# Gate columns last, the latent border reordered, gates as rows through memory, and the last unit tile by tile

**Trace summary.** One profiled execution on the slowest core, in us unless ns is written; L12 is line 12 of the kernel. 1 busy time (PEld: TensorE's weight loads), 2 busy tenths in 40 slices (PEclk: granted clock), 3 DMA queues, 4 the chain that ended last, 5 costly groups with the idle time before them and its releaser, 6 DMA issues.

```text
span 2188.0 us, 29739 instructions
## 1 busy us (share of the span) xinstructions
PE 2110.7 (96%) x9732; PEld 1746.1 (80%) x9732; DVE 1574.4 (72%) x2506; ACT 1097.3 (50%) x1683; POOL 11.6 (1%) x25
## 2 busy tenths in 40 slices
PE   7999999999999999979899999999999979999988
PEld 6888888888887878757788888888888868878867
DVE  5766777787879888857787778778765565556654
ACT  5444554445444444436544445454444365867742
POOL 0000000000000000000000000000000000000000
PEclk9999999999999999979999999999999989999999
DMA  7876678878766666647688777778744536433333
GB/s 294 293 281 252 239 276 320 301 283 289 264 254 235 228 256 227 222 166 259 232 296 297 289 296 298 278 293 285 301 185 173 192 125 240 173 131 139 136 134 134
DMA packets 93395, 523.34 MB, mean 239 GB/s; under 512 B 10337, under 2 KB 10593, under 8 KB 47489
## 3 DMA queue, kind: packets, MB, share of 16 engines
q1 hardware_dynamic: 90736, 509.60, 63.8%
q0 software_dynamic: 2032, 8.46, 1.1%
q10 hardware_dynamic: 544, 4.19, 0.5%
HBM read 518.01 MB, written 4.19 MB: 239 GB/s over the span
## 4 chain that ended last, share of the span: by engine, by line
PE 86%; DVE 5%; ACT 4%; issue 2%; DMA 2%; DVEq 0%; SPq 0%; ACTq 0%
PE bank L441 78%; PE bank L459 2%; DMA raw<-units 2%; DVE w_lo L1426 1%; PE bank L578 1%; ACT w_hi L847 1%; DVE ada_raw L1437 1%; PE bank L682 1%; PE bank L481 0%; PE bank L784 0%; PE bank L782 0%; PE bank L475 0%; PE bank L515 0%; DVE rbuf L1542 0%; PE bank L488 0%
## 5 line engine op out<-in xcount | busy, mean ns | idle before, releaser
L847 ACT ACTIVATE w_hi<-raw 128x1024 fp32r<-128x1024 f32 (+2 forms) x702 | 726.0, 1047 | 899.2 <-PE bank L441 665.8
L1426 DVE TENSOR_TENSOR w_lo<-raw,w_hi 128x1024 fp32r<-128x1024 f32 (+2 forms) x702 | 832.9, 1207 | 409.5 <-ACT w_hi L847 407.1
L441 PE MATMUL bank<-w_hi,xa_hi 128*128 128x512 f32 x1952 | 770.9, 395 | 5.6 <-DVE w_lo L1426 2.8
L441 PE MATMUL bank<-w_hi,xa_lo 128*128 128x512 f32 x1952 | 761.6, 390 | 0.0
L441 PE MATMUL bank<-w_lo,xa_hi 128*128 128x512 f32 x1952 | 761.2, 390 | 0.0
L441 PEld LDWEIGHTS bank<-w_hi,xa_hi 128*128 128x128 f32 x1952 | 367.7, 188 | 82.8 <-issue 6.1
L441 PEld LDWEIGHTS bank<-w_hi,xa_lo 128*128 128x128 f32 x1952 | 367.2, 188 | 77.6
L441 PEld LDWEIGHTS bank<-w_lo,xa_hi 128*128 128x128 f32 x1952 | 367.7, 188 | 74.6
L441 PE MATMUL bank<-w_hi,xb_hi 128*128 128x512 f32 (+2 forms) x864 | 336.9, 390 | 6.6 <-DVE rbuf L1563 3.6
L441 PE MATMUL bank<-w_hi,xb_lo 128*128 128x512 f32 (+2 forms) x864 | 330.2, 382 | 0.0
L441 PE MATMUL bank<-w_lo,xb_hi 128*128 128x512 f32 (+2 forms) x864 | 330.0, 382 | 0.0
(11 more groups left out here) (237 smaller groups left out, 1241.3 us busy)
## 6 DMA issues: line engine op xcount, KB each, us to landing
raw<-units SPq DMA_DIRECT2D x351, 1024.0 KB, 4.8
ada_raw<-ada_units SPq DMA_DIRECT2D x256, 512.0 KB, 5.5
rows<-ln_rows POOLq DMA_DIRECT2D x8, 512.0 KB, 3.8
res<-x SPq DMA_DIRECT2D x4, 512.0 KB, 7.6
held<-res ACTq DMA_DIRECT2D x1, 2048.0 KB, 11.9
rows<-norm_row POOLq DMA_DIRECT2D x2, 1024.0 KB, 6.2
res<-held ACTq DMA_DIRECT2D x1, 2048.0 KB, 7.8
out<-res SPq DMA_DIRECT2D x4, 512.0 KB, 7.5
```

The costliest lines, as they stand in the source:

```text
L441: last = pe.matmul(ps[t][:, 0:cols], l, r, start=c == 0 and k == 0, stop=c == CPU * units_of - 1 and k == 2)
L847: act.activation(half_of(w_hi, n0, i), half_of(raw, n0, i), ACT.Copy).then_inc(hi_done, 1)
L1426: dve.tensor_tensor(half_of(w_lo, n0, i), half_of(raw, n0, i), half_of(w_hi, n0, i), ALU.subtract)\
```

**Starting point.**

- median of 3 runs: 2192.15 us (2191.84 to 2194.24)
- profiled execution, its own time: 2189.68 us
- span of its profile: 2188.0 us
- TensorE (PE) busy: 2110.7 us, 96%
- VectorE (DVE) busy: 1574.4 us, 72%
- ScalarE (ACT) busy: 1097.3 us, 50%
- TensorE, share of the chain that ended last: 86%
- DMA: 523.34 MB, 239 GB/s over the span

**Reference program.**

```python
# first block, attention layer
hdn = rmsnorm(x, norm_b)
proj = hdn @ w_in_b                              # 2048 x (3*2048 + 2048)
q_all, gate = proj[..., :3*E_B], proj[..., 3*E_B:]
for g, (window, dilation) in enumerate(DILATED_PAIRS):
    o_g, lse_g = dilated_window_attention(apply_rope(q_all[:, :, g]), k_shared, v_shared, window, dilation)
merged = sum of softmax(lses)[g] * outs[g]
x = x + (merged * silu(gate)) @ w_out_b
x = rmsnorm(x, norm_f)

# second block
shift, scale, gate = split(silu(c) @ ada_w[0] + ada_b[0], 3)
x = x + gate * gmlp_mixer(rms_norm(x, norm_g[0]) * (1 + scale) + shift, ...)
h_kv = rms_norm(x, kv_norm_g) * (1 + kv_scale) + kv_shift
c_kv, k_r = split(h_kv @ w_dkv, [512])           # 2048 x 576
shift, scale, gate = split(silu(c) @ ada_w[1] + ada_b[1], 3)
h = rms_norm(x, norm_g[1]) * (1 + scale) + shift
c_q, z = split(h @ w_in, [512])
q = rms_norm(c_q, g_qa) @ w_uq
o = causal_block_attention(q_nope, q_rope, k_nope, k_rope, v)
x = x + gate * ((o * silu(z)) @ w_out)
```

**Change tried.** The columns of `in_b` now come in four sets of twelve units (three dilations of four heads) and then sixteen units of gate columns. The heads of a set are worked on in the next twelve units, and the last heads in the gate units. Unweighted outputs are held in `res` (`weighed`), and the gate multiplies them a block of four heads at a time. The rotation of queries is cut into smaller pieces, and ScalarE's and VectorE's head work stands between the two halves of a split. Loops over sets are written out, and modulation units follow a table of their own.

At the latent border the squares of the first three column blocks are taken inside `out_g`, the last block is added and squared tile by tile, `dkv`'s modulation of all groups comes ahead of `in_q`'s, which reads a copy of the turned rows, and `dkv` units load only their 288 columns. The gates are transposed once (16 x 128), stored to DRAM and read back as rows on all partitions. In `out_q` the last head's outputs are weighed and turned inside a unit, and the last unit runs all its chunks for tile 0 before tile 1, with one store for each tile.

```diff
-HEAD_STEPS = {2: [("scores", 0)], 5: [("turn", 0), ("scores", 1)], 6: [("weigh", 0)],
-              8: [("turn", 1), ("scores", 2)], 9: [("weigh", 1)], 11: [("turn", 2), ("scores", 3)],
-              12: [("weigh", 2)], 13: [("turn", 3)], 14: [("weigh", 3)]}
-TAIL_STEPS = {1: [("scores", 0)], 3: [("turn", 0), ("scores", 1)], 4: [("weigh", 0)],
-              5: [("turn", 1), ("scores", 2)],
-              6: [("weigh", 1), ("turn", 2), ("scores", 3), ("weigh", 2), ("turn", 3), ("weigh", 3)]}
+HEAD_STEPS = {2: [("scores", 0)], 4: [("turn", 0), ("scores", 1)], 5: [("weigh", 0)],
+              6: [("turn", 1), ("scores", 2)], 7: [("weigh", 1)], 8: [("turn", 2), ("scores", 3)],
+              9: [("weigh", 2)], 10: [("turn", 3)], 11: [("weigh", 3)]}
+SET_UNITS, GATE_UNITS = 12, 16
+ADA_STEPS = [{0: 1, 1: 1, 2: 1, 3: 1, 5: 1, 7: 1, 8: 1, 11: 1}] + 3 * [{1: 2, 2: 1, 3: 1, 8: 1, 10: 1, 11: 2}] + [{}]
...
# SyncE, dkv units
+            while n0 < UNIT0["in_q"]:
+                sp.wait_ge(lo_done, 2 * (n0 - 2) + 2)
+                dst, src = (a.rearrange("p (i n) -> p i n", i=2)[:, :, 0:CPU // 2 * width(n0)] for a in (raw[n0 % 2][:], units[n0]))
+                sp.dma_start(dst, src).then_inc(raw_in[n0 % 2], 16)
+                n0 += 1
...
# SyncE, the last store
+            for t in range(NT):
+                sp.wait_ge(res_ready if t else last_added, 8 + 4 if t else 2)
+                sp.dma_start(out[t * P:(t + 1) * P, 3 * NB:], res[:, t, 3 * NB:]).then_inc(stored, 16)
...
# GpSimd
+            def load_gates(i, k, free, value):
+                pool.wait_ge(small_free[k % 2], small_read(k))
+                pool.dma_start(gate_rows[i:i + 1].rearrange("u (c p) -> (u c) p", p=P), gate_cols[:]).then_inc(gate_out, 16)
+                pool.wait_ge(gate_out, 16 * (i + 1))
+                pool.wait_ge(free, value)
+                pool.dma_start(rows[:], gate_rows[i:i + 1].to_broadcast([P, D])).then_inc(gate_in, 16)
...
# TensorE, product(): order of the chunks and tiles of a unit
+                    order = [(cc, t) for cc in range(CPU) for t in range(NT)]
+                    if by_tile:
+                        order.sort(key=lambda ct: ct[1])
+                    for cc, t in order:
...
-            def spread(k0, d, ks=0, j=0):
-                bank = use(k0, ks, j)
-                pe.matmul(bank[:], ones, diag[d], start=True, stop=True).then_inc(small_done, 1)
+            def turn_gates(name):
+                at = MOD0[name]
+                pe.wait_ge(mod_ready, (at + KC) // 4)
+                pe.transpose(use(SMALL0[name])[0:KC, 0:P], mod[:, at:at + KC], ident).then_inc(small_done, 1)
...
+            for j in range(4):
+                for b in range(3):
+                    product("in_b", 3 * j + b, xa, then=lambda q: set_step(j, 4 * b + q),
+                            before=None if j or b else await_rows)
             for b in range(4):
-                product("in_b", b, xa, then=lambda q: set_step(4 * b + q, 0, False), before=None if b else await_rows)
...
+                product("in_b", 12 + b, xa, then=lambda q: set_step(4, 4 * b + q))
...
-                        ahead=None if b else (TURN0["xq"], side), split=lambda g: 8 + 2 * g + 1)
-
-            pe.wait_ge(rows_split, 8 + 16)
-            product("in_q", 0, xa)
+                        ahead=None if b else (TURN0["xq"], side), split=lambda g: 8 + g + 1)
+
+            product("in_q", 0, xa, first_group=0, split=lambda g: 16 + g + 1)
...
# TensorE, out_q
+            def last_output(q, cc):
+                if q == 2 and cc == 0:
+                    k = k0 + LATENT_USES["weigh", 3]
+                    weigh(use(k, 12, 3), k0 + LATENT_USES["turn", 3], 6 * 3, (4 * 3 + 3) * P)
+                if q == 2 and cc == 2:
+                    turn_outputs(3, g0 + 5, 3)
+            product("out_q", 1, xb, b0=OUT_BLOCKS[1], qs=range(3), n0=3, mid=last_output,
+                    then=lambda q: latent_step(3 + q, 3, 2) if q < 2 else None)
...
+            product("out_q", 3, xb, b0=OUT_BLOCKS[3], qs=range(3), n0=12)
+            product("out_q", 3, xb, b0=OUT_BLOCKS[3], qs=(3,), n0=15, by_tile=True)
...
# ScalarE, the latent border
+                    if half == 1 and b:
+                        act.wait_ge(res_ready, 4 + b)
+                        for t in range(NT):
+                            steps.did(act.activation(ubuf[:, t, :], res[:, t, (b - 1) * NB:b * NB], ACT.Square,
+                                                     accum_out=block_sums[:, t, b - 1:b]))
...
+            for g in range(8):
+                at = TURN0["xq"] + g
+                act.wait_ge(turned, at + 1)
+                modulated(turn_bank[at % 2], g, 1, "kvshift", g)
+                act.activation(turned_rows(g), turn_bank[at % 2][:], ACT.Copy).then_inc(turn_free[at % 2], 1)
+                if g in (3, 5):
+                    split_hi(UNIT0["dkv"] + 2 + (g - 3) // 2)
...
+            for q in range(4):
+                for i in range(2):
+                    late_modulated(2 * q + i)
+                split_hi(n0 + q)
...
# VectorE, a step of a set
+            def set_step(j, q, m):
+                n = UNIT0["in_b"] + SET_UNITS * j + q + 2
+                now, before = (HEAD_STEPS.get(i, ()) if j else () for i in (q, q - 1))
+                for part, h in now:
+                    k = k0 + 20 * (j - 1) + HEAD_USES[part, h]
                     if part == "weigh":
-                        take_out(h, k, j)
+                        take_out(h, k, j - 1)
                     elif part == "scores":
-                        mask_scores(h, k, j)
...
+                if j and q == 0:
+                    rope_query(j - 1, 2, ((0, 0), (0, S)))
+                lo_half(n, 0)
...
+                lo_half(n, 1)
...
+                if j < 4 and 4 <= q < 8:
+                    rope_query(j, 0, ((q // 2 - 2, q % 2 * S),))
+                if j < 4 and q in (9, 10):
+                    rope_query(j, 1, ((q - 9, 0), (q - 9, S)))
+                if j == 4 and q in (4, 8, 12):
+                    apply_gate(q // 4 - 1)
...
+            for t in range(NT):
+                if t:
+                    dve.wait_ge(half_used, 2 * UNITS)
+                else:
+                    dve.wait_ge(tile_done, 1)
+                steps.did(dve.tensor_tensor(rbuf[:, t, :], banks[2 * (OUT_BLOCKS[3] % 2) + t][:], rows[:, 3 * NB:], ALU.mult))
+                steps.wait()
+                dve.tensor_tensor(res[:, t, 3 * NB:], res[:, t, 3 * NB:], rbuf[:, t, :], ALU.add)\
+                    .then_inc(res_ready if t else last_added, 1)
```

More of the change, by code:

```diff
@@ L243, in build @@
         heads_out = side_flat[:, 0:NT * NB].rearrange("p (t n) -> p t n", t=NT)
-        gates = res
+        weighed = res
         q_t = side_flat[:, NT * NB:].rearrange("p (g s) -> p g s", g=4 * DIL)
-        diag = [side_flat[:, i * NB:(i + 1) * NB] for i in range(2)]
         yrows = side_flat[:, 2048:3072].rearrange("p (t n) -> p t n", t=NT)
@@ L275, in build @@
         weighted, squared = sem("weighted"), sem("squared")
+        gated = sem("gated")
+        last_added = sem("last_added")
         factor_ready, scaled = sem("factor_ready"), sem("scaled")
@@ L357, in _ @@
             sp.dma_start(mask[:], masks).then_inc(mask_in, 16)
-            n0, pairs = n0 + 4, (ADA_UNITS - m0) // 2
-            with Loop(sp, pairs) as j:
+            with Loop(sp, (UNIT0["in_b"] - UNIT0["out_a"]) // 2) as j:
+                for i in range(2):
+                    load_unit(UNIT0["out_a"] + 4 + i, 2, j)
+                    load_ada(m0 + i, 2, j)
+            n0, m0 = UNIT0["in_b"] + 4, 8 * ADA0["in_b"] + 2
+            for table in ADA_STEPS:
+                for q in range(SET_UNITS if table else GATE_UNITS):
+                    load_unit(n0)
+                    n0 += 1
+                    for _ in range(table.get(q, 0)):
+                        load_ada(m0)
+                        m0 += 1
+            with Loop(sp, (UNIT0["out_g"] - UNIT0["out_b"]) // 2) as j:
                 for i in range(2):
@@ L362, in _ @@
                     load_ada(m0 + i, 2, j)
-            n0 += 2 * pairs
+            n0, m0 = UNIT0["out_g"] + 4, 8 * ADA0["out_g"] + 2
             sp.dma_start(mask[:, 0:640], rope_2).then_inc(mask_in, 16)
+            with Loop(sp, (ADA_UNITS - m0) // 2) as j:
+                for i in range(2):
+                    load_unit(n0 + i, 2, j)
+                    load_ada(m0 + i, 2, j)
+            n0 += ADA_UNITS - m0
+            while n0 < UNIT0["dkv"]:
+                load_unit(n0)
+                n0 += 1
+            while n0 < UNIT0["in_q"]:
+                sp.wait_ge(lo_done, 2 * (n0 - 2) + 2)
+                dst, src = (a.rearrange("p (i n) -> p i n", i=2)[:, :, 0:CPU // 2 * width(n0)] for a in (raw[n0 % 2][:], units[n0]))
+                sp.dma_start(dst, src).then_inc(raw_in[n0 % 2], 16)
+                n0 += 1
             with Loop(sp, (UNITS - n0) // 2) as j:
@@ L368, in _ @@
```

(241 more changed lines are left out.)

393 lines of the change are left out of this document (153 added, 240 removed).

**Estimate beforehand.** The prediction took the kernel to be bound by TensorE where the change acts. Its terms, 16 - 5 + 11 + 6 + 5 = 33 us, took 2192 to about 2159 us, with a range of 2146 to 2172.

**After the run.** The kernel now needs 0.67% less time.

The changed kernel takes 2177.6 us (median of 4 runs, 2176.12 to 2178.7) against 2193.2 us before (4 runs, 2191.84 to 2197.85). The ratio is 0.9933, with a 95% interval of 0.992 to 0.9946. The forecast was 2159 us with a range of 2146 to 2172: the direction was right, the time lies outside the range.

What follows compares the result with a forecast made beforehand.

Steps and rivals of the forecast that it cites:

- The softmax of the last set: Around the last set's softmax, sixteen units run beside it with gate columns last, so TensorE's waits go: 16 us gained.
- 5 us of new stalls for sets of twelve units: In the sets, now twelve units instead of sixteen with the same head work on VectorE: 5 us lost.
- The forecast's strongest way to the other side: VectorE about a microsecond late per set unit, gates' memory trips stop first addition: 48 us back, 2207 us; slower: chance 0.04.
- The latent border: At the latent border, earlier squares, one modulation less before the first product and loads of 288 columns give 11 us.
- The eight products with ones: On TensorE, eight all-ones products of 0.86 us each become two small turns: 6 us gained.
- The end: At the kernel's end, last outputs turned inside a unit (3.6 us wait gone) and a tile-wise last unit: 5 us together.

**Why the prediction was wrong: the order of VectorE's queue in the short sets, not its load.**

The main cause of the measured outcome: the change as a whole saved 15.6 us because three of its parts (the latent border, the gates as rows, the end) saved about 25 us (with the attention layer's old order put back, the changed kernel took 2168.9 us against 2193.2 to 2193.9 us for the kernel before) and the fourth, gate columns last, lost 9 to 12 us of it. That fourth part lost because two pieces of VectorE's work stood one step too late in its queue: TensorE waited for each until VectorE had done what it was told to do first, which itself waited for the unit that TensorE had just run. With the rotation of the first query block one unit earlier the kernel took 2153.7 us, with the last gates also ahead of a split 2147.2 us, so the two misplaced pieces cost 2177.6 - 2147.2 = 30.4 us.

- **The softmax of the last set, forecast to give 16 us.** The idea was right: beside sixteen units of gate columns it costs TensorE no waiting, and the 10.8 us of waits for exponents are gone. With its two faults mended the new order is worth 2168.9 - 2147.2 = 21.7 us against the old one, though 7.7 us of waits on the second query block are still in it. So the 16 us were too low as well; what makes up the rest was not taken apart.
- **5 us of new stalls for sets of twelve units. This is the step that failed.** The prediction took VectorE's amount of work as the risk and spread a small price over the set. The stalls were few, large and placed: 3.1 us once and 5.1 us three times, where the third product of a set (its units 8 to 11) needs the banks that the last piece of the first block's rotation still reads, and 4.8 us once before the last heads are turned. Behind each the next matmuls ran slowly: the units right behind the four waits took 7.34, 8.24, 8.46 and 7.07 us where a unit takes 5.45 us, 9.3 us more. So the real price was 18.3 + 9.3 us for the rotation and 4.8 + 2.5 us for the gates, 34.9 us by the trace and 30.4 us by the measured times. In the sets of sixteen units this rotation also stood behind splits, but it was done in step 9 and its banks were needed only by unit 12.
- **The forecast's strongest way to the other side, VectorE late in every set unit.** It did not happen. VectorE was busy 71 of 92 us in a set, and with the modulation sums in the sets cut to 64 of 1024 columns the waits on the rotation stayed at 18.3 us and the kernel at 2175.0 us. Nor did the gates' two trips through memory stop an addition: none of TensorE's listed waits is on them.
- **The latent border, forecast to give 11 us, gave 4.7 us.** The traces show where; no run was made for it alone, so the cause is read and not shown. The narrow loads did leave the chain there, where one padded load had stood for 6.19 us. But the wait for the normalized rows fell only from 8.7 to 7.5 us. ScalarE's chain there is, after the change:

```profile
1777.89 0.68 ACT w_hi L891
1778.57 1.24 ACT ubuf L1281 x4
...
1779.83 0.49 ACT block_sums L1286 x4
...
1780.66 1.28 ACT L1289
...
1782.19 0.73 ACT ubuf L1293 x2
```

The squares of the third column block (L1281) stand behind the splits of the last units, and with them the sums and the load of the root's table (L1289) begin only when the last product is over. It looks like the same fault a third time. Then eight groups take 1.5 us each on ScalarE for one modulation and one copy (1.02 us for two halves, 0.49 us), against 2.06 us for two modulations: 4.4 us at most. By marks on the two chains the stretch up to the products behind the narrow ones won 5.5 us (50.1 to 44.6 us) and the rest up to the first latent step lost 0.8 us (59.2 to 60.0 us), with a whole load of 5.71 us on the chain that was not on it before.

- **The eight products with ones, forecast at 6 us, gave 7.1 us.** The stage with four of them became 3.4 us shorter, as 4 x 0.86 us says; the other four took 3.7 us at the end.
- **The end, forecast at 5 us, gave 15 us with the other four products in it.** By the chain before: 3.7 us for the products, 2.3 us for the first of them waiting, 0.7 us for a head's output, 3.6 us for the gated block, 2.9 us because the four units behind that ran at 24.66 instead of 21.8 us, and about 2 us behind the last product, 15.2 us in all. After, the same stretch is without a gap:

```profile
2117.97 54.70 PE bank L489 x240
2172.66 0.02 issue
2172.68 0.70 DVE rbuf L2253
2173.39 0.02 issue
2173.41 0.69 DVE res L2255
```

The forecast's term held only the 3.6 us wait and a little for the tail; it left out the first product's 2.3 us and the slow units. The border missed by 6 us down, and the end, without the products, by 6 us up (11.3 us where 5 us were forecast). That the sum of these parts still came out near 22 us is luck.

**What to carry to other kernels.**

When work between two engines is moved to another step of a table, check for each piece not only how long it takes but which event the pieces ahead of it in the same queue wait for: a short piece behind something that waits for unit n cannot be ready for unit n + 1, however idle the engine is. Where a schedule is made shorter, go through the buffers in the order in which they come round (here two pairs of banks, so a product needs the banks of the one two before it) and place the last reader a full step ahead. A wait that keeps its length when its engine is given less to do elsewhere is made by what stands right ahead of the piece; one that shrinks is a matter of load.

**What the runs showed of the hardware that had not been expected.**

The clock made the stalls of the rotation half as costly again (9.3 us on top of 18.3 us). PEclk is the granted clock as a share of TensorE's full speed. These are windows of the changed kernel ahead of the stall, in it, of the half unit behind it, and after that:

```profile
core 0: us, PE busy (x) PEld busy (x) DVE busy (x) ACT busy (x) POOL busy (x), PEclk, DMA share, GB/s
606.00:624.00 18.00, 18.00 (x89) 15.04 (x88) 15.53 (x34) 8.62 (x15) 0.00 (x0) 1.00 0.37 121
624.60:629.60 5.00, 0.01 (x1) 0.00 (x0) 4.82 (x12) 0.43 (x1) 0.00 (x0) 0.86 0.47 193
629.66:634.90 5.24, 5.24 (x12) 4.13 (x13) 0.41 (x1) 0.00 (x0) 0.00 (x0) 0.50 0.52 200
635.30:640.00 4.70, 4.70 (x27) 3.97 (x26) 0.58 (x2) 1.73 (x3) 0.00 (x0) 1.00 0.00 0
```

TensorE had run without a gap, then stood for 5 us, and the granted clock was 0.50, that is 1.2 GHz of 2.4, for the next 5.2 us: twelve matmuls of 512 columns started 0.43 us apart instead of 0.23 us. The unit with these matmuls took 8.24 us instead of 5.45 us, so a stall of 5.1 us cost 7.9 us. The Trainium skill (TensorE: Matmul & The Clock Gate, "Part 1: The HAM clock gate (the "warmup" mystery)") has the clock at one of two levels, 1.2 or 2.4 GHz, by how busy the array has been; the trace agrees, with 0.50 and 1.00. Two other things were seen. The waits on the rotated second query block (L1610, 7.7 us in six pieces, three of them of 2.2 to 2.3 us) fell to 1.1 us when VectorE had less to do in the sets, but a single run of that kernel gained only 2.6 us by it. And the trace's idle time and slow units add up to some 4 us more than the runs gave back when the rotation was moved (27.6 us against 23.9 us). Of that, 2.0 us stand in longer waits of TensorE for half splits (4.5 us where it had been 2.5 us); the rest was not followed.
